# Second-layer memory keys and values projected between the layers, with the first norm on VectorE alone

## Chip, cores and metric

The kernel runs on the 8 cores of one Trainium2 chip. Each core loads its own slice of the inputs and computes 128 of the 1,024 output rows; nothing is exchanged between cores. The metric is device microseconds of the slowest core, the median over runs.

## The reference

Two layers of an encoder with 1,024 tokens of width 1,024. Layer 0 uses windowed grouped attention, layer 1 dilated attention in three groups; both also attend with 4 heads to 256 memory tokens, whose keys and values come from a weight matrix of the layer's own:

```python
for i in range(DEPTH):                       # DEPTH = 2
    q, k, v, mq, gate = split_proj(einsum('bld,de->ble', x, w_in[i]), SPLIT)
    o_mix = mixer_a(...) if i == 0 else mixer_b(...)
    mk, mv = split(einsum('bmd,de->bme', mem, w_mkv[i]), 2)     # 4 heads x 128 each
    o_mem = softmax(mq @ mk.T * 128 ** -0.5) @ mv
    y = concat([o_mix, o_mem]) * silu(gate)
    x = layer_norm(ALPHA * x + einsum('ble,ed->bld', y, w_out[i]), ln_g[i], ln_b[i])
```

## The kernel before

Every matmul operand is held as a high and a low half; one product of 128x128 weights is three matmuls (L1045 high-high, L1046 high-low, L1047 low-high). A weight piece is 128x1024 words (512 KB). It goes through three engines: SyncE loads it into one of three `raw` buffers (`load_piece`, L832), ScalarE casts the high half into a ring slot (`weight_high`, L1489), VectorE subtracts to make the low half (`weight_low`, L1768), and TensorE may then use it. The load of piece n waits in SyncE's queue until VectorE has split piece n-3. The ring `w_ops` has three slots, so the cast of piece n waits until TensorE has used up the piece that had the slot before; in the second layer a fourth slot (`w_spare`) is added.

Every engine runs one instruction stream that the program writes out by hand: for each step T of a layer it looks up in a few tables what is due at T. `UNITS_A` is the table of the first layer. It begins with 16 memory units, a key (`mk`) and a value unit (`mv`) for each of 4 heads and each of 2 layers, two steps each, every one 8x3 matmuls of 256 columns. The eight of the second layer go out to DRAM (`spill_memory`) and come back at the end of the layer. After a value unit the 256 columns are transposed (L1176, two transposes, a "fill"). Then follow 8 units for memory queries and gates (`mq`, `g`) from step `MEM_AT`, which need all eight x chunks, and from `GROUPS_AT` the attention groups, which need the other eight (`REST`). The x chunks are 344 KB each: SyncE loads them (`load_x`, at step 3(k-1)), ScalarE casts the high half at step 7+3k (`tokens_at`, L1621), GpSimd makes the low half (L989).

On ScalarE the order inside a step is: transposed values, bank out (`unit_out`), operand cast, x chunk, weight cast. On VectorE: transposed values, softmax and gate work, weight low, operand low.

The output projection of the first layer takes 16 weight pieces (m), 8 for each half of the columns, over 6 token tiles (five of 128 tokens, the last of 48). The last three pieces are held, and the tiles are finished one after another in the order 0, 1, 2, 3, 5, 4. A finished tile is added to x (`add_branch`), gets its statistics and moments on VectorE, its 1/deviation on GpSimd (`deviation`, L1003), is centred and scaled by g on VectorE (`norm_scaled`, L1990), multiplied by 1/deviation on ScalarE (L1671), shifted by b on GpSimd (`shifted`, L1009), transposed on TensorE (`tokens_turned`, L1280) and split into the second layer's operand (`tokens_high` L1651, `tokens_low` L1768). The transposes use two banks in turn, each of which is free when VectorE has made the low half of what was in it. The last tile of 48 tokens takes a way of its own: its lower half goes from ScalarE (`last_tile_out`, L1688) by a DMA (`join_last`) to VectorE. Then the second layer begins with project(UA, ...), which is placed ahead of the last two transposes.

Of the kernel before, what the change touches and what calls it, by code (L numbers as in the profile page):

```python
# [79 lines left out]
X_AT, X_EVERY = 7, 3  # L80
REST_AT, REST_EVERY = 34, 3
# [3 lines left out]
MEM_KV_STEPS, MEM_STEPS, GROUP_STEPS = 8, 8, 32  # L85
# [6 lines left out]
EARLY_HEADS, EARLY_TILES = 6, 2  # L92
LAG_MASK, LAG_EXP, LAG_NORM, LAG_T, LAG_PT, LAG_PV, LAG_Y = 1, 1, 2, 3, 4, 5, 6
# [12 lines left out]
def first_layer():  # L106
# [139 lines left out]
for _i in range(MEM_HEADS):  # L246
    for _layer in range(DEPTH):
        FILLS[MEM_KV_STEPS * _i + 4 * _layer + 6] = (_layer, _i, 2 * _i, 2, P)
for _u in range(KV):
    _s = GROUPS_AT + GROUP_STEPS * _u  # L250
    for _at, _t, _n, _rows in ((11, 0, 4, P), (13, 4, 4, P)):
        FILLS[_s + _at] = (None, _u, _t, _n, _rows)
# [14 lines left out]
PIECES_OUT_A = 16  # L267
FIRST_OUT_A = PIECES_A
FIRST_B = FIRST_OUT_A + PIECES_OUT_A
# [63 lines left out]
def encoder(nc, x_cols, x_rows, mem_cols, weights, rope_cos, rope_sin, own_cos, own_sin, mask_near,  # L333
            mask_far, mask_own, sink, ln_g, ln_b, identity, out):
    ctx = ExitStack()
    with ctx:
# [34 lines left out]
        mem_v = kv[:, 2 * L:4 * L].rearrange("p (h a t d) -> p h a t d", h=MEM_HEADS, a=2, t=2)  # L371
        b_v = kv[:, 4 * L:B_KV].rearrange(
# [5 lines left out]
        b_mq = q_ops[:, 6 * DH:6 * DH + 2 * HALF].rearrange("p (a n) -> p a n", a=2)  # L378

# [76 lines left out]
        mem_dram = nc.dram_tensor("mem_scratch", [MEM_HEADS, P, 2, 2, MEM], F32, kind="Internal").ap()  # L456
# [28 lines left out]
        mem_out = [sem("mem_out0"), sem("mem_out1")]  # L485
        mem_back = sem("mem_back")
# [10 lines left out]
        ln_rows = sem("ln_rows")  # L497
# [64 lines left out]
        for t in range(TOKEN_TILES):  # L562
# [14 lines left out]
        x_first_b = x_no["x1", TOKEN_TILES - 1, 1] + 1  # L577
        fill_last = {}
        for step, (layer, i, t, n, _) in FILLS.items():
            fill_last[layer, i] = max(fill_last.get((layer, i), -1), x_no["fill", step])  # L580

        def value_unit(U):

            unit = UNITS[U]
            if U >= UA:
                j = HEAD_JOB[unit.index]
                return x_no["values", HEAD_JOB[unit.index - 1], 1] if unit.index else None
            order = [(layer, i) for i in range(MEM_HEADS) for layer in range(DEPTH)] + [
                (None, u) for u in range(KV)]
            place = order.index(unit.index if unit.kind == "mv" else (None, unit.index))  # L590
            return fill_last[order[place - 1]] if place else None

        def k_place(kind, index):

            if kind == "mk":
                layer, i = index
# [155 lines left out]
        def job_b(j):  # L752
            return TILES_A + j
# [1564 lines left out]
```

## Time and profile before

| | |
|---|---|
| median of 2 runs | 1043.5 us (1042.51 to 1044.49) |
| the profiled execution | 1026.26 us, slowest core's span 1024.4 us (cores 1021.9 to 1024.4) |
| TensorE busy | 995.9 us, 97% of the span, 6164 matmuls |
| VectorE, ScalarE, GpSimd busy | 684.2, 470.2, 57.0 us |
| DMA | 120.69 MB, mean 118 GB/s; 228, 286 and 251 GB/s in the first three fortieths |

TensorE is busy nearly throughout. The places where it stands idle are the start, the change of layers near 640 to 690 us and the end; what the change is worth is read there. Each row of the timeline gives start, duration, engine, line, operation, operands, and, in brackets, the idle time before it and what ended it. Matmuls overlap, so the pace is the distance between starts, not the duration.

### The profile page before, as it was taken

The numbers are of one execution on the slowest core, as the hardware profiler recorded it, in microseconds if no ns is written. First come the engines' busy times: TensorE is split into PE (matmuls) and PEld (weight loads), VectorE is DVE, ScalarE is ACT, GpSimd is POOL, SyncE is SP. The second block draws the span as 40 slices with busy tenths as digits, with TensorE's granted clock in tenths as the row PEclk, the third lists the DMA queues.
The fourth block names the chain that finished last, engine by engine and source line by source line (L and its number), as shares of the span: only waits on it lengthen the run. The fifth ranks groups of instructions, "written<-read, shape, count | busy, mean of one in ns | idle before, by whom it ended". The sixth has DMA issues, their size and how long they took to land.

```text
span 1024.4 us, 16575 instructions; the slowest of 8 cores (1021.9 to 1024.4 us)
## 1 busy us (share of the span) xinstructions
PE 995.9 (97%) x6164; PEld 926.2 (90%) x6164; DVE 684.2 (67%) x1602; ACT 470.2 (46%) x975; POOL 57.0 (6%) x51
## 2 busy tenths in 40 slices
PE   5999999999999999999999999979999999999997
PEld 5999989999999899989987777779999999999985
DVE  4546666867676767657764243767777777777787
ACT  5745543543444344425444111355554555455553
POOL 0421000000000000000000000610000000000000
PEclk9999999999999999999999999989999999999999
DMA  8993212111111111111235662254455444544453
GB/s 228 286 251 102 77 56 60 59 55 56 56 56 57 64 53 56 56 55 42 84 106 184 206 208 80 90 172 145 129 160 163 147 142 148 160 127 124 124 166 123
DMA packets 38928, 120.69 MB, mean 118 GB/s; under 512 B 4560, under 2 KB 7888, under 8 KB 38848
## 3 DMA queue, kind: packets, MB, share of 16 engines
q1 hardware_dynamic: 38848, 119.63, 38.3%
q8 instruction: 50, 0.82, 0.3%
q14 instruction: 30, 0.25, 0.1%
HBM read 108.34 MB, written 11.08 MB: 117 GB/s over the span
## 4 chain that ended last, share of the span: by engine, by line
PE 90%; DVE 3%; DMA 3%; POOL 2%; ACT 1%; issue 1%; SPq 0%; DVEq 0%; ACTq 0%; POOLq 0%
PE proj L1045 20%; PE proj L1047 19%; PE proj L1046 19%; PE out L1047 4%; PE out L1046 4%; PE out L1045 4%; PE scores L1045 3%; PE scores L1047 3%; PE scores L1046 3%; PE turn L1127 3%; DMA raw<-weights 1%; PE out L1409 1%; POOL work L1009 1%; PE out L1153 1%; PE turn L1368 1%
## 5 line engine op out<-in xcount | busy, mean ns | idle before, releaser
L1045 PE MATMUL proj<-ops,w_ops 128*128 128x344 f32 (+2 forms) x1024 | 338.9, 331 | 10.9 <-DVE ops L1768 10.3
L1047 PE MATMUL proj<-ops,w_ops 128*128 128x344 f32 (+2 forms) x1024 | 333.5, 326 | 0.0
L1046 PE MATMUL proj<-ops,w_ops 128*128 128x344 f32 (+2 forms) x1024 | 332.5, 325 | 0.0
L1768 DVE SCALAR_TENSOR_TENSOR w_ops<-raw,w_ops 128x1024 fp32r<-128x1024 f32 (+1 forms) x133 | 162.4, 1223 | 123.0 <-ACT w_ops L1489 117.7
L1045 PEld LDWEIGHTS proj<-ops,w_ops 128*128 128x128 f32 x1024 | 194.0, 189 | 17.4 <-issue 9.9
L1046 PEld LDWEIGHTS proj<-ops,w_ops 128*128 128x128 f32 x1024 | 194.2, 190 | 5.3
L1047 PEld LDWEIGHTS proj<-ops,w_ops 128*128 128x128 f32 x1024 | 193.7, 189 | 5.7
L1489 ACT CAST w_ops<-raw 128x1024 fp32r<-128x1024 f32 (+1 forms) x132 | 137.8, 1046 | 113.6 <-PE scores L1216 33.6
L1562 ACT CAST ops<-turn 128x448 fp32r<-128x448 f32 (+3 forms) x96 | 35.5, 383 | 91.5 <-PE turn L1127 91.2
L1587 ACT ACTIVATE work<-work,soft 128x385 f32<-128x385 f32 (+2 forms) x96 | 56.8, 592 | 35.2 <-DVE soft L1801 32.3
L1793 DVE COPY work<-sinks_neg 128x1 f32<-128x1 f32 (+1 forms) x72 | 10.7, 149 | 84.9 <-PE scores L1047 84.9
L1768 DVE SCALAR_TENSOR_TENSOR ops<-turn,ops 128x448 fp32r<-128x448 f32 (+5 forms) x108 | 47.5, 453 | 15.0 <-ACT ops L1562 10.6
L1127 PE MATMUL turn<-ident,work 128*128 128x128 f32 (+2 forms) x276 | 45.9, 272 | 0.8 <-DVE work L1813 0.8
L1045 PE MATMUL proj<-w_ops,ops 128*128 128x512 f32 (+1 forms) x120 | 45.1, 376 | 1.5 <-DVE p_ops L1768 1.5
L1046 PE MATMUL proj<-w_ops,ops 128*128 128x512 f32 (+1 forms) x120 | 44.4, 370 | 0.0
L1045 PE MATMUL proj<-ops,kv 128*128 128x344 f32 x128 | 43.5, 340 | 0.8 <-issue 0.8
L1047 PE MATMUL proj<-w_ops,ops 128*128 128x512 f32 (+1 forms) x120 | 44.1, 367 | 0.0
L1801 DVE CUSTOM_DVE_ANT_0 work<-scores,masks,sinks_neg 128x384 f32<-128x384 f32 (+1 forms) x72 | 43.7, 607 | 0.1
L1813 DVE TENSOR_SCALAR work<-work,soft 128x384 f32<-128x384 f32 (+2 forms) x96 | 40.2, 418 | 3.4
L1493 ACT COPY stage<-proj 128x344 f32<-128x344 f32 (+2 forms) x80 | 36.6, 457 | 10.8 <-PE proj L1047 10.5
L1047 PE MATMUL proj<-ops,kv 128*128 128x344 f32 x128 | 41.4, 323 | 0.0
L1046 PE MATMUL proj<-ops,kv 128*128 128x344 f32 x128 | 41.2, 322 | 0.0
(204 smaller groups left out, 1911.9 us busy)
## 6 DMA issues: line engine op xcount, KB each, us to landing
raw<-weights SPq DMA_DIRECT2D x151, 512.0 KB, 4.1
work<-weights SPq DMA_DIRECT2D x14, 512.0 KB, 4.3
y_scratch<-work SPq DMA_DIRECT2D x16, 344.0 KB, 2.3
stage<-y_scratch SPq DMA_DIRECT2D x16, 344.0 KB, 3.2
work<-x_cols SPq DMA_DIRECT2D x8, 344.0 KB, 7.5
work<-x_rows SPq DMA_DIRECT2D x1, 2560.0 KB, 14.4
x_scratch<-work SPq DMA_DIRECT2D x5, 512.0 KB, 2.6
mem_scratch<-kv SPq DMA_DIRECT2D x8, 256.0 KB, 5.8
```

Source lines behind the costliest of these rows:

```text
L1045: nc.tensor.matmul(dst, l[0], r[0], start=start, stop=False, **kw)
L1046: nc.tensor.matmul(dst, l[0], r[1], start=False, stop=False, **kw)
L1047: return nc.tensor.matmul(dst, l[1], r[0], start=False, stop=stop, **kw)
L1127: mm = nc.tensor.transpose(at_bank, a_s[n % 3][0:m, 1 + col:1 + col + P], ident[0:m, 0:m])
L1489: nc.scalar.copy(w_of(n)[:, 0, cols], raw_of(n)[:, cols]).then_inc(w_hi, 1)
L1493: return nc.scalar.copy(dst, src)
L1562: cp = nc.scalar.copy(high, src)
L1587: nc.scalar.activation(s, s, ACT.Exp, bias=low[0:m, n % 4:n % 4 + 1], scale=-1.0, accum_out=zsum[0:m, n % 4:n % 4 + 1]).then_inc(exp_done, 1)
L1768: return nc.vector.scalar_tensor_tensor(out=dst, in0=a, scalar=1.0, in1=b, op0=ALU.mult, op1=op)
L1793: nc.vector.tensor_copy(s[0:m, 0:1], start)
L1801: nc.vector.tensor_tensor_reduce(s[0:m, 1:1 + keys], scores_b[0:m, col:col + keys], what, 1.0, start, ALU.add, ALU.min, low[0:m, n % 4:n % ...
L1813: nc.vector.tensor_scalar(p, p, z, None, ALU.mult).then_inc(p_done, 1)
```

## The change

The eight memory units of the second layer leave the first layer's table: the memory phase has 16 steps in place of 32, and so the x chunks are due at step 2+2k in place of 7+3k and are loaded at step 2(k-1). Their low halves are made by VectorE, ahead of the weight low half of the same step, and no longer by GpSimd. The spill to DRAM and the way back go.

In their place the memory columns are loaded a second time at the end of the first layer, as two further pieces of weights (`FIRST_COLUMNS`, numbered between output pieces 12 and 13), followed by eight pieces of second-layer memory weights (`FIRST_MEM` on). TensorE runs them as `late_piece(0)` to `late_piece(7)`: four key pieces of 24 matmuls with 256 columns, four value pieces of 12 matmuls with 512 columns that need no transposes. The first five share the spare slot one after another, the next three take the slots of the held output pieces. The tiles are finished in the order 5, 0, 1, 2, 3, 4. The norm is centred, scaled and shifted by VectorE alone; GpSimd keeps only the power for 1/deviation. The last tile is normed in two halves.

```diff
-X_AT, X_EVERY = 7, 3
-REST_AT, REST_EVERY = 34, 3
...
-MEM_KV_STEPS, MEM_STEPS, GROUP_STEPS = 8, 8, 32
+X_AT, X_EVERY = 2, 2
+REST_AT, REST_EVERY = 20, 3
...
+MEM_KV_STEPS, MEM_STEPS, GROUP_STEPS = 4, 8, 32
...
-        for layer in range(DEPTH):
-            s = MEM_KV_STEPS * i + 4 * layer
-            add("mk", (layer, i), s, (MEM,))
-            add("mv", (layer, i), s + 2, (MEM,))
+        add("mk", i, MEM_KV_STEPS * i, (MEM,))
+        add("mv", i, MEM_KV_STEPS * i + 2, (MEM,))
...
-FIRST_B = FIRST_OUT_A + PIECES_OUT_A
...
+FIRST_COLUMNS = FIRST_OUT_A + PIECES_OUT_A - HELD
+FIRST_MEM = FIRST_OUT_A + PIECES_OUT_A + MEM_COLUMNS
+MEM_PIECES = 2 * MEM_HEADS
+FIRST_B = FIRST_MEM + MEM_PIECES
...
+def out_piece(m):
+    return FIRST_OUT_A + m + (MEM_COLUMNS if m >= PIECES_OUT_A - HELD else 0)
+def out_splits(m):
+    if m + AHEAD == PIECES_OUT_A - HELD - 1:
+        return [out_piece(m + AHEAD), FIRST_COLUMNS]
+    if m + AHEAD == PIECES_OUT_A - HELD:
+        return [FIRST_COLUMNS + 1, out_piece(m + AHEAD)]
+    return [out_piece(m + AHEAD)] + [FIRST_MEM] * (m + AHEAD == PIECES_OUT_A - 1)
...
+TILE_SPLITS = [[], [1], [2], [3], [4], [5, 6]]
+TILE_SPLITS = [[FIRST_MEM + j for j in due] for due in TILE_SPLITS]
...
+        last_slots = [spare_slot] + [out_piece(PIECES_OUT_A - HELD + i) % RING for i in range(HELD)]
...
+        def slot_of(n):
+            if n >= FIRST_MEM:
+                j = n - FIRST_MEM
+                return spare_slot if j < MEM_PIECES - RING_B else last_slots[(j - MEM_PIECES) % RING_B]
+            if FIRST_COLUMNS <= n < FIRST_COLUMNS + MEM_COLUMNS:
+                return RING_B + n - FIRST_COLUMNS
+            return n % RING
...
-                load_piece(FIRST_OUT_A + m + AHEAD + RAW)
-            load_piece(FIRST_B + RAW)
...
+                for n in [out_piece(AHEAD)] if m == 0 else out_splits(m):
+                    load_piece(n + RAW)
+            join_last(1)
+            for i, t in enumerate(TILE_ORDER):
+                sp.wait_ge(*normed(t, 1))
                 nc.sync.dma_start(x1_dram[t * P:t * P + n_tokens(t)], rows[0:n_tokens(t), t, :]
...
-            for k in range(2 * KC):
-                pool.wait_ge(xT_hi, k + 1)
-                nc.gpsimd.tensor_tensor(x_split(1, k), x_source(k), x_split(0, k).bitcast(F32),
-                                        ALU.subtract).then_inc(xT_lo, 1)
...
-            def shifted(t):
-                pool.wait_ge(ln_rows, t + 1)
-                nc.gpsimd.tensor_tensor(rows[:, t, :], rows[:, t, :], b_row, ALU.add).then_inc(ln_done, 1)
...
+            for n, t in enumerate(TILE_ORDER):
+                deviation(n, t, n_tokens(t))
...
-                order = [*range(TOKEN_TILES - 2), TOKEN_TILES - 1, TOKEN_TILES - 2]
...
+                for n, t in enumerate(TILE_ORDER):
...
+                        if n == 0:
+                            pe.wait_ge(w_lo, out_piece(m) + 1)
...
+                    if n >= 1:
+                        late_piece(n - 1)
+                    if n >= 2:
+                        tokens_turned(TILE_ORDER[n - 2])
+                tokens_turned(TILE_ORDER[-2])
+                late_piece(TOKEN_TILES - 1)
+                late_piece(TOKEN_TILES)
+                tokens_turned(LATE)
+                late_piece(TOKEN_TILES + 1)
                 for T in range(2):
                     project(UA, UNITS_B[0], 1, T)
-                tokens_turned(TOKEN_TILES - 2)
-                tokens_turned(TOKEN_TILES - 1)
...
+            def late_piece(j):
+                pe.wait_ge(w_lo, FIRST_MEM + j + 1)
+                w = w_of(FIRST_MEM + j)
+                if j < 2:
+                    pe.wait_ge(added, TOKEN_TILES + j + 1)
+                elif j < MEM_HEADS:
+                    pe.wait_ge(late_lo, j - 1)
+                elif j == MEM_HEADS:
+                    pe.wait_ge(late_lo, MEM_HEADS - 1)
+                    pe.wait_ge(added, TOKEN_TILES + 3)
...
-                if n == FIRST_B:
+                if n == FIRST_MEM:
...
-                elif n >= RING:
+                elif n == FIRST_COLUMNS:
+                    act.wait_ge(s_ready, TILES_A)
+                elif before_in_slot(n) is not None:
                     act.wait_ge(*used[before_in_slot(n)])
...
+                last_tile_out(1)
+                for n in range(1, TOKEN_TILES - 1):
+                    late_high(n - 1)
+                    for piece in TILE_SPLITS[n]:
+                        weight_high(piece)
+                    if n >= 2:
+                        tokens_high(TILE_ORDER[n - 2])
+                for piece in TILE_SPLITS[TOKEN_TILES - 1]:
+                    weight_high(piece)
+                tokens_high(TILE_ORDER[-3])
+                tokens_high(TILE_ORDER[-2])
+                weight_high(FIRST_B - 1)
                 weight_high(FIRST_B)
...
+                tokens_high(LATE)
+                weight_high(FIRST_B + 1)
                 own_tokens(0)
-                tokens_high(TOKEN_TILES - 1)
+                late_high(MEM_HEADS)
+                late_high(MEM_HEADS + 1)
                 own_tokens(1)
-                for n in range(1, AHEAD_B):
-                    weight_high(FIRST_B + n)
+                weight_high(FIRST_B + 2)
+            def late_high(n):
+                act.wait_ge(late_used, n + 1 if n < MEM_HEADS else MEM_PIECES)
+                src, high, _ = late_ends(n)
+                nc.scalar.copy(high, src).then_inc(late_hi, 1)
...
+                    for k in tokens_at(T):
+                        dve.wait_ge(xT_hi, k + 1)
+                        less(x_split(1, k), x_source(k), x_split(0, k)).then_inc(xT_lo, 1)
...
+                    moments(n, t, n_tokens(t), TOKEN_TILES + n + 1)
+                    if t == LATE:
+                        weight_low(TILE_SPLITS[n][0])
+                    if n > 0:
+                        normalise_tile(t, parts)
+                    if 1 <= n < TOKEN_TILES - 1:
+                        late_split_low(n - 1)
+                        for piece in TILE_SPLITS[n]:
+                            weight_low(piece)
+                    if n == 1:
+                        normalise_tile(TILE_ORDER[0], 1)
+                    if n >= 2 and t != LATE:
+                        tokens_low(TILE_ORDER[n - 2])
+                weight_low(TILE_SPLITS[-1][1])
+                tokens_low(TILE_ORDER[-3])
+                tokens_low(TILE_ORDER[-2])
...
+            def normalise_tile(t, parts):
+                r = rows[0:n_tokens(t), t, :]
+                norm_scaled(PLACE[t], r, t, n_tokens(t), 0, parts)
+                norm_shifted(PLACE[t], NORM_PLACE[t], r, t, n_tokens(t), 0, parts)
...
+            def late_split_low(n):
+                dve.wait_ge(late_hi, n + 1)
+                src, high, low_half = late_ends(n)
+                less(low_half, src, high).then_inc(late_lo, 1)
...
```

What stands on SyncE behind the first three pieces that wait for a split (x_cols are the x chunks, weights the pieces), before:

```order
L832 DMA raw<-weights 128x1024 x3
L837 DMA work<-x_cols 128x688
L832 DMA raw<-weights 128x1024
L837 DMA work<-x_cols 128x688
L832 DMA raw<-weights 128x1024 x2
L837 DMA work<-x_cols 128x688
```

and in the change (the x chunks are chunks 1 to 5 here):

```order
L896 DMA raw<-weights 128x1024 x3
L901 DMA work<-x_cols 128x688
L896 DMA raw<-weights 128x1024
L901 DMA work<-x_cols 128x688
L896 DMA raw<-weights 128x1024
L901 DMA work<-x_cols 128x688
L896 DMA raw<-weights 128x1024
L901 DMA work<-x_cols 128x688
```

Now an x chunk stands behind every single piece; before, every third place for an x chunk passed to a second piece.

On ScalarE around the end of the output projection (w_ops are casts of pieces, masks<-scores is the last tile's way out), before:

```order
L1489 CAST w_ops<-raw 128x1024 x5
L1489 CAST kv<-raw 128x1024
L1671 ACTIVATE work<-work,rstd 128x1024 x2
L1651 CAST ops<-turn 128x4x128 x2
L1671 ACTIVATE work<-work,rstd 128x1024
```

and in the change (q_ops<-raw are the memory columns, the three w_ops behind them are output pieces 13 to 15, the first kv<-raw is the piece of `late_piece(0)`):

```order
L1546 CAST w_ops<-raw 128x1024 x2
L1546 CAST q_ops<-raw 128x1024 x2
L1546 CAST w_ops<-raw 128x1024 x3
L1546 CAST kv<-raw 128x1024
L1747 COPY masks<-scores 96x512
L1737 CAST kv<-scores 128x256
L1546 CAST kv<-raw 128x1024
```

The last tile's way out has moved up behind the first late piece, and the columns stand between pieces 12 and 13.

On VectorE for one tile in the middle (tile 2; turn are transposed tokens), before:

```order
L1967 SCALAR_TENSOR_TENSOR work<-work,proj 128x512
L1973 BN_STATS stats<-work 128x6
L1978 BN_AGGR mv<-stats 128x2
L1981 TENSOR_SCALAR mv<-mv 128x1
L1768 SCALAR_TENSOR_TENSOR ops<-turn,ops 128x4x128 x2
L1990 SCALAR_TENSOR_TENSOR work<-work,mv,stage 128x1024
```

and in the change:

```order
L2034 SCALAR_TENSOR_TENSOR work<-work,proj 128x512
L2040 BN_STATS stats<-work 128x6
L2045 BN_AGGR mv<-stats 128x2
L2048 TENSOR_SCALAR mv<-mv 128x1
L2057 SCALAR_TENSOR_TENSOR work<-work,mv,stage 128x1024
L2068 SCALAR_TENSOR_TENSOR work<-work,rstd,stage 128x1024
L1827 SCALAR_TENSOR_TENSOR kv<-scores,kv 128x256
L1827 SCALAR_TENSOR_TENSOR kv<-raw,kv 128x1024
L1827 SCALAR_TENSOR_TENSOR ops<-turn,ops 128x4x128 x2
```

Three instructions have come in between the moments and the transposed tokens: the shift, a late unit's low half and a late piece's low half.

## Rows read from the trace of the kernel before

**Rows 1.** PE timeline at the start: start, duration, what; 256-column matmuls

```profile
19.19 0.28 PE L1046 MATMUL proj<-ops,w_ops 128*128 128x256 f32 x1
19.31 0.28 PE L1047 MATMUL proj<-ops,w_ops 128*128 128x256 f32 x1
```

**Rows 2.** Chain of waits, first 70 us: a fill, and the first memory query

```profile
23.92 0.22 PE turn L1176 x2
...
61.11 0.16 PE proj L1045
```

**Rows 3.** SP timeline: issues of piece 6 (L832) and x chunks (L837)

```profile
17.47 0.43 SPq L837 DMA_DIRECT2D work<-x_cols  x1
19.29 0.33 SPq L832 DMA_DIRECT2D raw<-weights  x1
19.66 0.43 SPq L837 DMA_DIRECT2D work<-x_cols  x1
```

**Rows 4.** DMA issued in 8 to 18 us, by line: count, size, median us to landing

```profile
work<-x_cols SPq DMA_DIRECT2D x1, 344.0 KB, 6.9
```

**Rows 5.** DMA issues of the whole span, the same columns

```profile
raw<-weights SPq DMA_DIRECT2D x151, 512.0 KB, 4.1
...
stage<-y_scratch SPq DMA_DIRECT2D x16, 344.0 KB, 3.2
work<-x_cols SPq DMA_DIRECT2D x8, 344.0 KB, 7.5
...
masks<-masks SPq DMA_DIRECT2D x2, 96.0 KB, 2.2
```

**Rows 6.** Stretches: busy of PE, PEld, DVE, ACT, POOL, then clock, DMA share, GB/s

```profile
30.00:60.00 30.00, 30.00 (x257) 30.00 (x256) 16.67 (x20) 21.03 (x37) 12.22 (x7) 1.00 1.00 278
```

**Rows 7.** ACT and DVE timelines at the start: weight cast, x cast, low half

```profile
37.75 0.77 ACT L1621 CAST ops<-work 128x688 fp32r<-128x688 f32 x1
38.42 1.05 ACT L1489 CAST w_ops<-raw 128x1024 fp32r<-128x1024 f32 x1
...
24.05 1.22 DVE L1768 SCALAR_TENSOR_TENSOR w_ops<-raw,w_ops 128x1024 fp32r<-128x1024 f32 x1 [1.84 <-ACT w_ops L1489]
```

**Rows 8.** PE timeline at the change of layers: idle rows and the 512-column pace

```profile
636.18 0.39 PE L1045 MATMUL out<-w_ops,ops 128*128 128x512 f32 x1
636.41 0.39 PE L1046 MATMUL out<-w_ops,ops 128*128 128x512 f32 x1
...
654.82 1.09 PE L1280 MATMUL turn<-ident,work 128*128 128x128 f32 x8 [0.78 <-POOL work L1009]
...
667.67 1.09 PE L1280 MATMUL turn<-ident,work 128*128 128x128 f32 x8 [2.77 <-POOL work L1009]
671.22 1.16 PE L1280 MATMUL turn<-ident,work 48*128 48x48 f32 x8 [2.46 <-DVE ops L1768]
673.24 0.62 PE L1045 MATMUL proj<-ops,kv 128*128 128x344 f32 x1 [0.85 <-issue]
```

**Rows 9.** The view of rows 6, two stretches after the idle time

```profile
674.00:676.00 2.00, 2.00 (x9) 2.00 (x8) 0.36 (x1) 2.00 (x3) 0.00 (x0) 0.50 0.00 0
676.00:678.00 2.00, 2.00 (x14) 2.00 (x13) 2.00 (x3) 1.86 (x3) 0.00 (x0) 0.98 0.03 2
```

**Rows 10.** DVE, POOL and ACT timelines at the change of layers

```profile
637.14 0.69 DVE L1967 SCALAR_TENSOR_TENSOR work<-work,out 128x512 f32<-128x512 f32 x1 [0.75 <-PE out L1047]
...
638.92 1.28 DVE L1990 SCALAR_TENSOR_TENSOR work<-work,mv,stage 128x1024 f32<-128x1024 f32 x1
...
643.08 2.34 DVE L1990 SCALAR_TENSOR_TENSOR work<-work,mv,stage 128x1024 f32<-128x1024 f32 x1
...
647.59 1.29 DVE L1768 SCALAR_TENSOR_TENSOR ops<-turn,ops 128x512 fp32r<-128x512 f32 x2 [0.28 <-ACT ops L1651]
...
639.13 1.50 POOL L1003 TENSOR_TENSOR rstd<-mv,power 128x1 f32<-128x1 f32 x1 [100.36 <-DVE mv L1981]
...
657.41 0.56 ACT L1688 COPY masks<-scores 96x512 f32<-96x512 f32 x1
```

More of the change, by code:

```diff
@@ L246 @@
 for _i in range(MEM_HEADS):
-    for _layer in range(DEPTH):
-        FILLS[MEM_KV_STEPS * _i + 4 * _layer + 6] = (_layer, _i, 2 * _i, 2, P)
+    FILLS[MEM_KV_STEPS * _i + 6] = ("mv", _i, 2 * _i, 2, P)
 for _u in range(KV):
@@ L561, in encoder @@
                     count("A", T, ("odd", due[2]))
-        for t in range(TOKEN_TILES):
+        for t in TILE_ORDER:
             for g in range(2):
@@ L587, in value_unit @@
                 return x_no["values", HEAD_JOB[unit.index - 1], 1] if unit.index else None
-            order = [(layer, i) for i in range(MEM_HEADS) for layer in range(DEPTH)] + [
-                (None, u) for u in range(KV)]
-            place = order.index(unit.index if unit.kind == "mv" else (None, unit.index))
+            order = [("mv", i) for i in range(MEM_HEADS)] + [("v", u) for u in range(KV)]
+            place = order.index((unit.kind, unit.index))
             return fill_last[order[place - 1]] if place else None
@@ L1174, in a_values_turned @@
                 for c in range(n):
-                    first = c * P if layer is not None else (t0 + c) * P
+                    first = c * P if kind == "mv" else (t0 + c) * P
                     mm = nc.tensor.transpose(bank[0:size, c * P:(c + 1) * P],
@@ L1540, in split_high @@
                     act.wait_ge(*free)
-                if unit.kind == "k" and layer == 0 and unit.index == 0:
-                    for b in range(2):
-                        act.wait_ge(mem_out[b], 64)
                 if layer == 1 and unit.half == 0:
@@ L1565, in fill_high @@
             def fill_high(T):
[L1566 removed]
+                kind, i, t, n, size = FILLS[T]
                 key = ("fill", T)
                 act.wait_ge(t_ready, x_no[key] + 1)
[L1569 to L1570 removed]
+                free = slot_free(kind, i, pv_done, pv_through)
                 if free is not None:
                     act.wait_ge(*free)
[L1574 to L1577 removed]
+                slot = 0 if kind == "mv" else (i + 1) % 2
                 nc.scalar.copy(a_v[0:size, slot, 0, t:t + n, :].rearrange("p t d -> p (t d)"),
@@ L1821, in fill_low @@
             def fill_low(T):
-                layer, i, t, n, size = FILLS[T]
+                kind, i, t, n, size = FILLS[T]
                 key = ("fill", T)
-                slot = layer if layer is not None else (i + 1) % 2
+                slot = 0 if kind == "mv" else (i + 1) % 2
                 v = [a_v[0:size, slot, h, t:t + n, :].rearrange("p t d -> p (t d)") for h in range(2)]
@@ L2266, in weight_pieces @@
                                           for e in order[2 * m:2 * m + 2]], axis=1))
+    at = FIRST_COLUMNS
+    pieces[at:at] = [mem_cols.reshape(P, KC * MEM)[:, i * D:(i + 1) * D] for i in range(MEM_COLUMNS)]
+    pieces += [tile(w_mkv[1], i * DH) for i in range(MEM_HEADS)]
+    pieces += group(w_mkv[1], [(MEM_HEADS + i) * DH for i in range(MEM_HEADS)])
     for j, (kind, h) in enumerate(B_BLOCKS):
```

240 lines of the change are left out of this document (114 added, 126 removed).

## The prediction

> **What bounds the kernel now.** TensorE is busy for 97% of the span, so I looked for the places where it is not, in the timeline of that engine, and then for what those places wait for. At the start it waits for memory columns, which the change leaves alone. After that it runs without a gap: 256-column matmuls start 0.12 us apart [rows 1], so a memory unit of 24 takes 2.9 us, and the first memory query starts at 61.1 us [rows 2]. At the change of layers it stands idle four times, 0.78 + 2.77 + 2.46 + 0.85 = 6.9 us, for the norm's way over VectorE, ScalarE and GpSimd [rows 8], and comes back at half clock: 9 matmuls in 2 us at 0.50 against 14 at 0.98 [rows 9], 2.7 us long from 673.24 on, which costs 1.2 us. So 8.1 us are there to be covered by work moved to this place. The price is paid where the work is taken from, the first 60 us, where the DMA engines are full (share 1.00, 278 GB/s [rows 6]) while TensorE never waits.
>
> My sum is made against the profiled execution, 1026.3 us. The median of the two runs shown is 1043.5, 17.2 us longer; I add the same difference to the median.
>
> **What TensorE loses and gets.** Out of the first layer go eight units (8 x 2.88 = 23.0 us) and four fills of 0.22 us [rows 2]: 23.9 us, so with nothing late the first memory query would start at 61.1 - 23.9 = 37.2 us. Between the layers come four key pieces (96 matmuls at 0.12 = 11.5 us) and four value pieces (48 with 512 columns at 0.23 us [rows 8] = 11.0): 22.6 us. By itself this saves 1.3 us.
>
> **The start.** The first memory query needs all eight x chunks. In the new order SyncE issues a piece and behind it an x chunk; that piece waits for a low half on VectorE, and ScalarE now casts the x chunk before the next weight of its step. So a loop closes. A low half lets SyncE issue a piece, 0.37 us later the x chunk [rows 3]; it lands L later; ScalarE casts it and, 0.67 us after that start, a weight of 1.05 us; VectorE makes the low half, 1.22 us [rows 7]; that low half lets SyncE issue again. With 0.1 us of hand-overs the loop takes L + 3.4 us and brings two pieces, for which TensorE needs 5.8. It therefore binds as soon as L is over 2.4 us. Before, a chunk was asked for ten steps (14 us) ahead of its cast; now it is four steps, and the issue itself comes late in them.
>
> Chunk 1 is issued as before at 17.47 us behind the same three pieces and lands 6.9 us later [rows 3, 4], at 24.4, five us after the second unit, with whose end its step comes up, is done (19.3 [rows 1]). Up to here nothing differs from the trace. Chunks 3, 5 and 7 follow at L + 3.4 each, and behind chunk 7 stand its cast (0.77) and its low half (0.9, between the sizes seen), with hand-overs 1.8 us. For L: a piece alone lands after 4.1 us [rows 5]; the chunk's 344 KB behind it take 1.3 us at 278 GB/s, less the 0.37 of its later issue, 5.0; the even chunks run through the same loop in between and have transfers under way, so I take 5.2. Then the query starts at 24.4 + 3 x 8.6 + 1.8 = 52.0 us, **14.9 us late**. From below L is bounded by 3.2 us, where a transfer of this size has nothing ahead of it [rows 5]: 46.0 us, 8.8 late. From above by 7.5, the median of the eight chunks with full DMA engines [rows 5]: 58.9 us, 21.7 late. I keep near the lower of the two because the loop asks for 0.88 MB in 4.3 us, 204 GB/s, well under the 278.
>
> After this wait, about ten us long, TensorE should restart at half clock, which I price as at the change of layers: 1.2 us (bounds 0 and 2.4). Everything behind is paced by TensorE up to 630 us, so the delay is carried whole. The second half of x, in steps of 1.9 us, is asked for early enough and I cost it at nothing; its cover is 61 us of queries and gates. The low halves moved from GpSimd to VectorE (0.9 us each) find VectorE idle for nearly half of this stretch [rows 6], and cost only what chunk 7 shows.
>
> The Trainium skill has a rule for L, in DMA: Bandwidth & Descriptors, section Anatomy of one DMA: about 2 us fixed and the bytes at 436 GB/s, fitted on GpSimd's DMA path. By it piece and chunk land 4.0 us after the piece's issue, L is 3.65, an estimate, and the query would start at 47.4 us. For 512 KB it gives 3.2 us; this trace has 4.1.
>
> **The change of layers.** Four places, in order, counted from the end of output piece 12. (1) The columns are numbered between pieces 12 and 13, but lie in no ring slot; so piece 13 (number 63) falls in the slot of piece 12 (number 60), where before it took one that was free since piece 10. Piece 13's cast waits for TensorE's last matmul with 12: 1.05 + 1.22 + 0.15 = 2.4 us idle, and as pieces 14 and 15 come 1.15 us apart while the 48-token tile uses one in 0.92, 0.5 more: 2.9. (2) The load of the first late piece waits for the split of piece 13 and takes 4.1 us, to 6.5; ScalarE stands at its cast until 7.6, and behind it is the last tile's way out, 0.56 us [rows 10], then a DMA of 2.2 us [rows 5] and two additions of 0.7: 12.0 us. TensorE has finished tiles 5 and 0 by 9.9 and late_piece(0) wants tile 5's bank: 2.1. (3) VectorE now has per tile 1.8 us up to the moments, 3.1 for the norm (the power on GpSimd takes 1.50, the two passes 1.28 each), 0.4 for the late unit, 1.15 for a weight and 1.25 for transposed tokens, 7.7 us [rows 10], against TensorE's 4.15 + 2.9 + 0.9 = 8.0. It starts 3.2 us behind and gains 0.3 per tile: late pieces 1 and 2 come 0.45 and 1.05 us late, 1.5 together. (4) After the last tile TensorE has a late piece and one transpose (3.7 us); the next transpose wants tile 2's bank, whose low half stands on VectorE behind moments, weight, both norm halves and another weight: 7.5. **3.8 us idle.** The late pieces 5 and 6 stand behind it and can't fill it. The norm of the last tile itself is covered.
>
> Sum 10.3 us; bounds 4.0 (only the last, if the engines catch up) and 13. Half a clock price, 0.6. Without GpSimd's pass VectorE's scaling should take 1.28 and not 2.34 us [rows 10]; that is in the 7.7 already. Spill and way back (8 + 2 DMAs) lie beside work before and cost nothing; 10 loads of 512 KB come instead, in a stretch where the DMA engines are mostly idle.
>
> **Sum.** -23.9 + 14.9 + 1.2 + 22.6 + 10.3 + 0.6 - 8.1 = **+17.6 us**: 1043.9 against 1026.3, and 1061 against the median of 1043.5, 1.7% more. About 2%, 20.9 us, is what a measurement of this kernel can tell from no change.
>
> **Rivals.** (B) Slower by over 2%: the chunks land as late as in the trace, L at 7.5 us. For it: chunk 1 takes 6.9 us at a time when the loop has not begun to run full [rows 4], and all eight cores load at once; against: less is asked for. It decides from L = 6.3 on (3 x 1.1 us more give 20.9); at 7.5 the sum is +24.4, 1068. (C) Chunks land as the y transfers do, in 3.2 us: the query at 46.0, sum +11.5, 1055. The skill's DMA rule above points this way, with 1057 by its figure. (D) The change does what the new order of TensorE's work suggests: chunks are there in time, all 8.1 us are covered: -1.3 - 8.1 = -9.4, 1034. For it: TensorE does not wait anywhere in this stretch now, though the DMA engines are full [rows 6]; against: L would have to be under 2.4, below every row for such a size. A rival that it does nothing at the change of layers is inside my sum: 8.1 us of idle time go and 10.9 come.
>
> **Chances.** Forecast (L from 4.3 to 6.3, slower but within 2%) 0.45, B 0.36, C 0.13, D 0.06. Slower by over 2% is B, 0.36; faster by over 2% would need 20.9 us where only 9.4 can be had, 0.01, for what I do not see; within 2% the rest, 0.63. The range goes from 1041 to 1071: at the top stand the upper bounds of the loop and of the change of layers together (17.6 + 6.8 + 2.7 = 27.1), at the bottom most of C and the sum read on the profiled execution's level, 1044, as two runs and one profile do not tell at which level the next will lie.
>
> **What would show it.** ScalarE's x casts (128x688) waiting for the DMA from chunk 1 on, low halves of weights two by two 8 to 9 us apart, and the first 344-column matmul at 50 to 54 us with a wait for VectorE of about 10 us. At the change of layers a wait of 2.4 us at the first matmuls of the 48-token tile, one of 4 us at a transpose, no pass of 2.3 us on VectorE. I am wrong if the x casts don't wait, or if the span between first query and output projection grows.

## Result, and the profile after

The changed kernel takes 1063.67 us (median of 11 runs, 1061.68 to 1082.63) against 1042.82 (10 runs, 1027.45 to 1044.67): 20.9 us or 2.0% more by the medians. The ratio of the undisturbed runs is 1.0258 (95% 1.0183 to 1.0332), which leaves open on which side of 2% it lies; it is raised by two runs of the kernel before that lie near 1027.5 us, while the other eight are near 1043 (two levels, explained below). The forecast was 1061, range 1041 to 1071. On two of the three other chips on which the experiments ran, the change was run too and took 1047.7 against 1028.3 and 1046.65 against 1027.45, 19.4 and 19.2 us more.

The spans of four of the eight cores in the profiled execution:

```profile
core 2: 1060.6 us, clock 0.961
...
core 4: 1038.9 us, clock 0.986
core 5: 1041.0 us, clock 0.986
core 6: 1059.1 us, clock 0.959
```

Six cores are near 1059, two near 1040. The reason stands in the granted clock. Two stretches of core 2 and one of core 5, with columns as in [rows 6]:

```profile
688.00:847.00 159.00, 159.00 (x897) 152.68 (x896) 104.45 (x211) 76.85 (x141) 4.98 (x8) 0.81 0.45 136
847.00:1000.00 153.00, 153.00 (x984) 145.82 (x984) 115.29 (x252) 80.29 (x159) 4.55 (x6) 1.00 0.46 138
```

```profile
687.00:847.00 160.00, 160.00 (x1017) 151.98 (x1016) 117.51 (x234) 86.30 (x157) 6.63 (x9) 1.00 0.49 152
```

TensorE is busy without a gap on both, but core 2 gets 0.81 of its clock for 160 us and does fewer matmuls in them (897 against 1017 records). By these counts that costs it about 18 us; the spans of cores 2 and 5 lie 19.6 us apart. The same kernel therefore has levels some 17 to 20 us apart, and so has the kernel before, whose profile lies 16.6 below its median. Its profile has no such stretch, so that it is the same thing there is not shown. It fits that one of the ten executions of the kernel before with only its norm changed (an experiment below) has cores 2 and 3 at 1045.0 and 1046.8 us with a mean clock of 0.96, the others at 1024.5 to 1028.4. For the forecast's own steps I read core 5, which has none and is also the core that the rows ahead of the prediction come from.

TensorE's waits on core 5 from 30 to 700 us (what was waited for, us in all, times, longest):

```profile
PE proj L1074 <- issue: 7.0, 1, 7.0
PE turn L1334 <- DVE ops L1827: 4.0, 1, 4.0
PE scores L1243 <- DVE w_ops L1827: 3.6, 2, 2.4
PE scores L1074 <- DVE work L2031: 2.6, 1, 2.6
PE proj L1074 <- DVE w_ops L1827: 1.8, 2, 1.1
...
```

And where they lie, from TensorE's timeline: the first memory query; output piece 12 on the 48-token tile (no wait), then pieces 13 and 14; the first late piece; tile 3's transposes:

```profile
47.20 0.62 PE L1074 MATMUL proj<-ops,w_ops 128*128 128x344 f32 x1 [7.05 <-issue]
621.62 0.40 PE L1243 MATMUL scores<-w_ops,p_ops 128*96 128x512 f32 x1
...
624.69 0.47 PE L1243 MATMUL scores<-w_ops,p_ops 128*96 128x512 f32 x1 [2.45 <-DVE w_ops L1827]
627.01 0.74 PE L1243 MATMUL scores<-w_ops,p_ops 128*96 128x512 f32 x1 [1.14 <-DVE w_ops L1827]
637.31 0.55 PE L1074 MATMUL scores<-q_ops,kv 128*128 128x256 f32 x1 [2.60 <-DVE work L2031]
677.24 1.55 PE L1334 MATMUL turn<-ident,work 128*128 128x128 f32 x8 [4.00 <-DVE ops L1827]
```

These answer to [rows 2] and [rows 8]. The same core before, at output piece 12 on the same tile:

```profile
632.23 0.40 PE L1215 MATMUL scores<-w_ops,p_ops 128*96 128x512 f32 x1
```

With the query at 60.95 before (the chain's row of [rows 2] is its second matmul; on the other cores it starts at 59.3 to 59.9), the span of core 5 divides so, with output piece 12 taken at the row shown above:

| core 5, us | before | after | difference | forecast |
|---|---|---|---|---|
| start to first memory query | 60.95 | 47.20 | -13.8 | -23.9 + 14.9 = -9.0 |
| from there to output piece 12 | 571.3 | 574.4 | +3.1 | +1.2 |
| from there to the end | 392.2 | 419.4 | +27.2 | 22.6 + 10.3 + 0.6 - 8.1 = +25.4 |
| span | 1024.4 | 1041.0 | +16.6 | +17.6 |

The loop at the start, in ScalarE's x casts of chunks 1, 3, 5 and 7, all of which wait for the DMA, and the landing of the chunks:

```profile
22.68 0.77 ACT L1670 CAST ops<-work 128x688 fp32r<-128x688 f32 x1 [3.23 <-DMA work<-x_cols]
...
29.99 0.77 ACT L1670 CAST ops<-work 128x688 fp32r<-128x688 f32 x1 [2.17 <-DMA work<-x_cols]
...
37.64 0.77 ACT L1670 CAST ops<-work 128x688 fp32r<-128x688 f32 x1 [1.27 <-DMA work<-x_cols]
...
45.43 0.76 ACT L1670 CAST ops<-work 128x688 fp32r<-128x688 f32 x1 [1.31 <-DMA work<-x_cols]
```

```profile
work<-x_cols SPq DMA_DIRECT2D x7, 344.0 KB, 4.4
```

The turns are 7.3, 7.7 and 7.8 us, on average 7.6: a landing L of 4.2 us and the 3.4 of the loop. The clock behind the wait, to be read beside [rows 9]:

```profile
47.00:53.00 6.00, 5.80 (x20) 5.83 (x21) 1.33 (x2) 0.14 (x1) 0.00 (x0) 0.50 0.74 217
53.00:60.00 7.00, 7.00 (x45) 6.99 (x45) 1.60 (x4) 3.19 (x7) 0.00 (x0) 0.97 0.51 105
```

Six microseconds at 0.50, the lower of the two levels, where the forecast priced 2.7. VectorE's norm passes at the change of layers, against the 2.34 us of [rows 10]:

```profile
L2068 DVE SCALAR_TENSOR_TENSOR work<-work,rstd,stage 128x1024 f32<-128x1024 f32 x4 | 5.1, 1285 | 1.8 <-POOL rstd L1039 1.8
L2057 DVE SCALAR_TENSOR_TENSOR work<-work,mv,stage 128x1024 f32<-128x1024 f32 x4 | 5.1, 1284 | 0.0
```

### The profile page after: what moved, and what is told of

It reads as the page before. It is cut to its first block, busy times and chain, and to the rows that moved or that the text cites. A ratio compares the mean times of both kernels' runs of the same rounds, so it can differ in the third digit from the quotient of the medians.

```text
span 1060.6 us, 16430 instructions; the slowest of 8 cores (1038.9 to 1060.6 us)
## 1 busy us (share of the span) xinstructions
PE 1017.8 (96%) x6108; PEld 943.6 (89%) x6108; DVE 696.5 (66%) x1625; ACT 463.6 (44%) x962; POOL 20.5 (2%) x30
## 4 chain that ended last, share of the span: by engine, by line
PE 89%; DVE 4%; DMA 4%; issue 1%; ACT 1%; POOL 0%; SPq 0%; DVEq 0%; ACTq 0%
PE proj L1074 19%; PE proj L1076 18%; PE proj L1075 18%; PE out L1076 4%; PE out L1075 4%; PE out L1074 4%; PE scores L1074 3%; PE scores L1076 3%; PE scores L1075 3%; PE turn L1156 3%; DMA work<-x_cols 2%; DVE w_ops L1827 1%; PE out L1464 1%; PE turn L1424 1%; PE out L1182 1%
## 5 line engine op out<-in xcount | busy, mean ns | idle before, releaser
L1074 PE MATMUL proj<-ops,w_ops 128*128 128x344 f32 (+2 forms) x960 | 323.8, 337 | 20.8 <-DVE ops L1827 9.8
L1076 PE MATMUL proj<-ops,w_ops 128*128 128x344 f32 (+2 forms) x960 | 318.1, 331 | 0.0
L1075 PE MATMUL proj<-ops,w_ops 128*128 128x344 f32 (+2 forms) x960 | 317.5, 331 | 0.0
L1827 DVE SCALAR_TENSOR_TENSOR w_ops<-raw,w_ops 128x1024 fp32r<-128x1024 f32 (+1 forms) x128 | 155.0, 1213 | 107.5 <-ACT w_ops L1546 101.7
L1074 PEld LDWEIGHTS proj<-ops,w_ops 128*128 128x128 f32 x960 | 185.0, 193 | 27.1 <-issue 17.3
L1075 PEld LDWEIGHTS proj<-ops,w_ops 128*128 128x128 f32 x960 | 185.3, 193 | 5.3
L1076 PEld LDWEIGHTS proj<-ops,w_ops 128*128 128x128 f32 x960 | 184.9, 193 | 5.7
L1546 ACT CAST w_ops<-raw 128x1024 fp32r<-128x1024 f32 (+1 forms) x127 | 132.5, 1046 | 113.8 <-PE turn L1244 36.5
L1074 PE MATMUL proj<-w_ops,ops 128*128 128x512 f32 (+1 forms) x120 | 45.2, 377 | 3.9 <-DVE p_ops L1827 3.9
L1074 PE MATMUL proj<-ops,kv 128*128 128x344 f32 x128 | 45.1, 352 | 0.0
L1076 PE MATMUL proj<-ops,kv 128*128 128x344 f32 x128 | 43.1, 337 | 0.0
L1075 PE MATMUL proj<-ops,kv 128*128 128x344 f32 x128 | 43.0, 336 | 0.0
L1074 PE MATMUL out<-w_ops,ops 128*128 128x512 f32 x104 | 42.4, 408 | 0.0
L1075 PE MATMUL out<-w_ops,ops 128*128 128x512 f32 x104 | 42.3, 407 | 0.0
```

Source lines behind the costliest of these rows:

```text
L1074: nc.tensor.matmul(dst, l[0], r[0], start=start, stop=False, **kw)
L1075: nc.tensor.matmul(dst, l[0], r[1], start=False, stop=False, **kw)
L1076: return nc.tensor.matmul(dst, l[1], r[0], start=False, stop=stop, **kw)
L1546: nc.scalar.copy(w_half(n, 0, cols), raw_of(n)[:, cols]).then_inc(w_hi, 1)
L1827: return nc.vector.scalar_tensor_tensor(out=dst, in0=a, scalar=1.0, in1=b, op0=ALU.mult, op1=op)
```

## Experiments

The experiments ran on three chips, and each compares with the kernel before on its own chip: 1028.8 us for the first four, 1028.3 for the change once more, the three repairs, the fillers ahead of both halves and the stop, 1027.45 for the others. The change itself was not run on the first of these chips. Where I read stretches of a trace, the core has no stretch at 0.81 unless it is said.

**The start: an x chunk asked for one place earlier.**

```diff
-                    if T == X_EVERY * (k - 1):
+                    if T == max(0, X_EVERY * (k - 2)):
```

> The change, with each x chunk asked for one place earlier: chunk k stands on SyncE behind the piece of the step pair before its own. Loop theory: in the change a chunk is issued by the low half two pieces ahead of its cast, so two pieces share one turn of 7.6 us (x casts of odd chunks at 20.6, 28.1, 35.7, 43.4 us on core 4), more than TensorE's 5.8. One place earlier, three pieces share a turn, 2.5 us a piece against TensorE's 2.9: the first memory query starts at 38 to 41 us instead of 45.2 to 47.5, its wait falls from 6.6 to under 2 us, and a core that keeps its clock ends 5 to 8 us earlier, at 1031 to 1036 us. Rival, the DMA engines are the limit: the chunks only wait longer in the engines, L grows from 4.2 to 6 us or more, and the query stays at 44 us or later.

1043.25 us. The landing of the chunks and TensorE's wait on core 4:

```profile
work<-x_cols SPq DMA_DIRECT2D x7, 344.0 KB, 8.4
```

```profile
45.01 0.62 PE L1074 MATMUL proj<-ops,w_ops 128*128 128x344 f32 x1 [4.20 <-issue]
```

On that core of the change the same row said 4.4 us, and the query came at 45.20. The 38 to 41 us expected for the query and the 1031 to 1036 us are missed, and the rival's sign is there: the landing has doubled, and the DMA engines are 0.91 busy in 30 to 40 us, against 0.75. The query comes at 42.5 to 45.5 us over the cores instead of 45.2 to 49.9. But those two kernels ran on different chips, and that hides part of the gain: the time is 14.5 us over the kernel before, where the change itself is 19.2 and 19.4 over it on its two chips. The run with the three repairs, below, has the same edit on a chip with a run of the change, and there opening the loop is worth about 5 us. So the loop was there, and behind it stands the next limit, by these signs the DMA engines.

**Output pieces 13 to 15 in their old slots.**

```diff
...
-            return n % RING
+            return (n - MEM_COLUMNS if n > FIRST_COLUMNS else n) % RING
```

> The change, with output pieces 13 to 15 put back in the ring slots that they had before (13 takes the slot of piece 10, not of piece 12). Theory: the waits of 2.45 and 1.16 us of the 48-token tile go, and with them most of the half-clock matmuls behind them (about 1.5 us); the first late piece still waits 2.5 us for the last tile's way out, whose DMA takes 4.5 us. From piece 12's end to the first late piece 15.4 us become 10.5, and a core that keeps its clock ends about 5 us earlier, at 1034 to 1036 us. Rival: ScalarE's cast of the first late piece, which stands ahead of the last tile's way out, now holds it up; the first late piece waits 5 to 6 us and the gain is under 1.5 us.

1041.67 us. TensorE on core 5, piece 15 and the first late piece:

```profile
624.80 0.47 PE L1243 MATMUL scores<-w_ops,p_ops 128*96 128x512 f32 x1 [0.62 <-DVE w_ops L1827]
...
632.66 0.36 PE L1074 MATMUL scores<-q_ops,kv 128*128 128x256 f32 x1 [2.53 <-DVE work L2031]
```

The 3.6 us at pieces 13 and 14 have become 0.62 at piece 15, and the first late piece still waits 2.5. From piece 12 to the second layer's first projection it is 62.7 us against 67.4 on core 5 of the change: 4.7 us gained (63.2 against 67.6 in the mean of the eight cores). So stall (1) was the shared slot, and stall (2) does not come from it.

**Tile 3's transposes behind the sixth late piece** (on VectorE tile 2's low halves move ahead of the seventh piece's):

```diff
-                tokens_turned(TILE_ORDER[-2])
                 late_piece(TOKEN_TILES - 1)
+                tokens_turned(TILE_ORDER[-2])
...
-                weight_low(TILE_SPLITS[-1][1])
                 tokens_low(TILE_ORDER[-3])
+                weight_low(TILE_SPLITS[-1][1])
```

> The change, with the sixth late piece ahead of the transposes of tile 3 on TensorE, and tile 2's low halves ahead of the seventh late piece's on VectorE. Theory: the 4.0 us at the transposes of tile 3 are only an order of work, so they go, and the half clock behind them (about 1 us): a core that keeps its clock ends 4 to 5 us earlier, at 1034 to 1037 us. Rival: VectorE is full there, and what is late next (tile 3's low halves, or the last tile's norm, 1.3 us later) takes the wait back: gain under 1.5 us, with a wait of 2.5 us or more at the last tile's transposes.

1042.67 us. All that is left near that place:

```profile
678.13 0.50 PE L1074 MATMUL scores<-w_ops,q_ops 128*128 128x512 f32 x1 [0.41 <-DVE w_ops L1827]
```

67.4 became 62.1 us on core 5, 5.3 gained, partly because stall (2) was shorter on this core (1.2 us instead of 2.6); over the eight cores 67.6 became 62.5. The 4.0 us are gone on all of them: stall (4) was the order of work.

**The norm on VectorE, by itself, in the kernel before.**

```diff
-                if t < TOKEN_TILES - 1:
-                    shifted(t)
...
-                    nc.scalar.mul(rows[:, t, :], rows[:, t, :], rstd[:, t:t + 1]).then_inc(ln_rows, 1)
...
+                    if t < TOKEN_TILES - 1:
+                        norm_shifted(t, t, rows[0:m, t, :], m, 0)
```

> The kernel before, with the first norm on VectorE alone (one part of the change by itself): ScalarE's multiplication and GpSimd's shift go, VectorE does both in one pass of 1.28 us. Theory: no pass of 2.34 us is left on VectorE, GpSimd keeps only the powers, but VectorE now has 1.75 + 1.28 + 1.28 + 1.29 and about 0.45 us of waiting for the power, 6.05 us a tile against TensorE's 5.05; TensorE's idle time at the change of layers, 6.9 us before, is 5 to 9 us and the time the same within 3 us. Rival: the detour over ScalarE and GpSimd was the whole delay; the 0.8 + 2.8 us that TensorE waited for GpSimd go, and a core that keeps its clock ends 3 us or more earlier than 1023.5 us.

1028.55 us, ratio 1.0001 (0.9991 to 1.0012). TensorE's waits on core 0 at the change of layers:

```profile
PE turn L1278 <- DVE ops L1763: 6.3, 3, 3.5
PE proj L1043 <- issue: 0.8, 1, 0.8
```

The waits for GpSimd are gone and the same time, 6.3 + 0.8 us against 6.9 [rows 8], is now waited for VectorE. This part of the change neither gives nor takes.

**The change once more, on a second chip.**

> The change itself once more, unaltered, so that what follows has it on the same chip. In its first profile six cores had a stretch of about 160 us at a granted clock of 0.81 behind the change of layers (687 to 847 us on core 2) and ended near 1059 us, two had none and ended at 1039 and 1041. Theory A, the stretch belongs to the chip and the moment: here, where the kernel before was mostly at 1028 us, the change comes to 1042 to 1046 us. Theory B, every stop of TensorE of some us brings it, and the change has two long ones (7 us ahead of the first memory query, 4 us at a transpose) where the kernel before has one place: it comes to 1060 us or more in most runs here too.

1047.7 us (1045.91 to 1076.72), all eight spans between 1041.2 and 1044.1 in its profile: nearer to theory A, though two of its six runs lie at 1061 and 1077. The query starts at 48.4 to 51.1 us there, the chunks land in 4.7 to 5.6 us (medians of the cores), against 4.2 to 4.9 in the first profile.

**The three repairs together.**

> The change with the three repairs together: x chunks one place earlier (1 to 2 us; the transfers queue, 8.6 us to landing against 4.6), output pieces in their old ring slots (5.8 us from the end of piece 12 to the second layer), the sixth late piece ahead of tile 3's transposes (4.9 us). If they lie behind each other they add up: 12 us, a core that keeps its clock ends at 1027 to 1030 us, and the time is that of the kernel before within 5 us. If they share their gain (the later two stalls are waits of the same VectorE, which lags behind once TensorE comes earlier), new waits for VectorE of 2 us or more appear between late pieces, and the gain is 6 to 9 us.

1033.51 us, 14.2 under the change on that chip and 5.2 over the kernel before. From piece 12 to the projection 57.9 us on core 5 against 67.4: 9.5, nearly the sum of 4.7 and 5.3. The other 4.7 of the 14.2 us are left for the start, where the query comes earlier by even more. Here it is on core 1, in the change on this chip and in this run:

```profile
49.83 0.62 PE L1074 MATMUL proj<-ops,w_ops 128*128 128x344 f32 x1 [6.94 <-issue]
```

```profile
44.27 0.62 PE L1074 MATMUL proj<-ops,w_ops 128*128 128x344 f32 x1 [3.67 <-issue]
```

On the four cores without a stretch it comes at 43.0 us against 49.7, in the mean. The other four cores had a stretch at 0.81 in its profile.

**Fillers in TensorE's wait** (with the three repairs; 20 after the sixth and 20 after the seventh chunk):

```diff
+                        for chunks, count in ((6, 20), (7, 20)):
+                            pe.wait_ge(xT_lo, chunks)
+                            for _ in range(count):
+                                nc.tensor.matmul(OB[1][:, 0:MEM], xT[:, 0, 0, 0:P], xT[:, 0, 0, P:P + MEM],
+                                                 start=True, stop=True)
                         pe.wait_ge(xT_lo, KC)
```

> As the run with the three repairs, with 40 matmuls of 256 columns on data that is there already put into TensorE's wait ahead of the first memory query (20 after the sixth x chunk's low half, 20 after the seventh's), into a bank that nobody reads; they compute nothing that is used. If TensorE's idle time is what costs the clock, the granted clock stays at 1.00 in 40 to 50 us, the first query's unit runs at full pace and the time falls by 2 to 3 us; and if the stretches at 0.81 follow idle time, those that begin near 55 us (seen on two cores with x one place earlier, 16 us longer) are gone. If the fillers only delay the query, it starts later by 1 us or more and nothing is gained.

1037.85 us. The fillers stood ahead of both halves of the query's unit; the second 40, behind the wait, cost 5.0 us. Once only:

> The three repairs with the fillers once: in the run before, the memory query's unit has two halves and the 40 fillers ran ahead of both, so that TensorE did 5.0 us of useless matmuls ahead of the second. Theory: with them once, the 5 us go (1037.9 becomes 1033), and as the granted clock stays at 1.00 behind the wait, the stretch from the first query to output piece 13, 574 to 577 us with the repairs and 574.3 with the second fillers taken off, stays near 574.5: 1 to 2 us under the three repairs alone, 1031 to 1033 us. Rival: idle time is not what costs there; the time is that of the three repairs alone, 1033.5, or more.

1033.97 us, 6.5 over the kernel before, where the repairs alone were 5.2 over it on their chip. On core 5:

```profile
47.00:53.00 6.00, 6.00 (x41) 5.98 (x40) 0.90 (x2) 1.21 (x3) 0.00 (x0) 1.00 1.00 210
```

41 matmuls where the change has 20 in the same six microseconds. Compared row by row behind the query, the change has lost 2.9 us against the kernel before after eight microseconds and no more for the next 450; with the fillers it is 0.3. So half clock costs 2.6 to 2.9 us there. Core 5 is at the upper end: read the same way, over the first 60 matmuls behind the query, the eight cores of the change have lost 1.8 to 2.9 us, 2.2 in the mean, and with the fillers 0.1 or less. It did not show in the time, as the fillers delay the query by as much: on core 2 the last low half is ready at 45.6 and the query starts at 47.8.

**A stop by itself, in the kernel before.**

```diff
+                if k == KC - 1:
+                    for i in range(6):
...
+                        nc.gpsimd.memset(q_ops[:, 0:2 * D].bitcast(F32), 0.0).then_inc(slow, 1)
+                    pool.wait_ge(slow, 6)
```

> The kernel before with nothing but a stop of TensorE ahead of the first memory query: six memsets of 2048 columns on GpSimd (about 11 us) ahead of the last x chunk's low half, so that the query waits until about 67 us instead of starting at 59.7, a stop of 7 to 9 us like the one that the change has there. Price of a stop by itself: its length and the matmuls at half clock behind it, 1.2 us by the prediction and 2.8 to 3.1 us by what the change loses between the first query and output piece 12; so 8 to 12 us, 1036 to 1040 us. If stops also bring the long stretches at 0.81, some runs lie 16 us higher still, with the stretch beginning within some 10 us behind the query, more often than with the kernel before.

1038.07 us, 9.8 more. On core 5:

```profile
70.74 0.62 PE L1052 MATMUL proj<-ops,w_ops 128*128 128x344 f32 x1 [9.96 <-POOL ops L996]
```

```profile
72.00:74.00 2.00, 2.00 (x8) 2.00 (x8) 0.00 (x0) 0.00 (x0) 0.00 (x0) 0.50 0.80 322
74.00:76.00 2.00, 2.00 (x14) 2.00 (x14) 0.00 (x0) 0.00 (x0) 0.00 (x0) 0.99 0.02 8
```

The query comes 9.8 us later and 1.6 more are lost at half clock: a stop is paid in full, 11.1 us of span here, and no stretch at 0.81 came with it in the profile. Over the eight cores the waits are 8.2 to 10.0 us and the loss behind them 1.6 to 2.9 us, the least behind the longest wait. So the price of a restart varies from core to core, and these runs show no order by the length of the stop.

**x chunks two places earlier** (with repairs and fillers, `k - 3` in place of `k - 2`).

> As the run with the fillers once, with the x chunks two places earlier instead of one. Theory, DMA engines: once the loop is open, the transfers queue (8.6 us to landing at 0.8 to 0.9 of the engines); asking still earlier moves the x chunks ahead of pieces that are not needed yet, so the first query starts at most 1 to 2 us earlier, and TensorE waits for pieces before it; the time is the same within 2 us. If the place in SyncE's queue is still what delays the chunks, the query starts 3 us or more earlier, at 38 to 40 us, and the time falls as much.

1032.19 us, 1.8 less than with one place and still 4.7 over the kernel before, the best version of the change found. The last low half is ready 2.0 us earlier (mean of five cores). That is within the 1 to 2 us expected with the DMA engines as the limit. Cores 0 and 1 had a stretch at 0.81, which began here at 32 us, though TensorE did not stop ahead of the query (its last wait before, 2.1 us, ended at 27.4):

```profile
30.00:32.00 2.00, 2.00 (x20) 2.00 (x18) 2.00 (x3) 1.52 (x3) 0.00 (x0) 0.96 0.93 284
32.00:34.00 2.00, 2.00 (x17) 2.00 (x16) 0.66 (x1) 0.94 (x1) 0.00 (x0) 0.81 1.03 281
```

**The x low halves back on GpSimd, and the change on the same chip.**

> The change with one part undone: the low halves of the x chunks back on GpSimd. By the prediction VectorE has room for them and they stand beside the loop (the low half of the weight waits for ScalarE's cast, 1.05 us, while the x low half takes 0.9), so only the last chunk shows: 1.7 us on GpSimd against 0.9, the first query 0.8 us later or not at all; the time is that of the change within 2 us. Rival: the x low half is in the loop; without it a turn is 1 us or more shorter, the query starts 3 us or more earlier.

> The change itself on the chip of these three runs, to read them against: 1042 to 1048 us, or some 17 us more where a stretch at 0.81 falls into the run.

1049.75 against 1046.65 us, 3.1 more where at most 2 were expected. The query comes 1.2 us later in the mean of the cores (50.5 against 49.3). The turns of the loop are 8.0 us against 7.7 to 8.8 on core 0: the x low half is not in the loop. So 1.2 of the 3.1 us lie ahead of the query, where the last low half takes 1.6 to 1.8 us on GpSimd and 0.9 on VectorE. The rest lies mainly at the wait of the first late piece (3.5 and 3.7 us on cores 0 and 5, against 1.9 and 1.5), for which the last tile's DMA takes 4.3 and 5.6 us there, against 3.8 and 4.3; why it does is open. In the change on this chip the slowest core ends at 1045.0 and the fastest at 1040.8; before they lay 2.5 us apart.

## Why the prediction was right, and where not

**The sum.** 17.6 us forecast, 16.6 on core 5. On the other chips, where the query starts up to 4 us later than on core 5, it is 19.2 and 19.4. On the chip of the verdict, 20.9 by the medians. That the sum came so near is in part luck: by the table the start came out 4.8 us better than forecast, the restart and the change of layers 1.9 and 1.8 worse, and these cancel. So is the nearness of 1063.67 to 1061: the 17.2 us added for the level were taken over without a cause, and on the other two chips the change took 1047.

**The loop at the start** is what holds the query, by the mechanism forecast: x casts wait for the DMA from chunk 1 on, two pieces a turn, the wait in front of the query 6.4 to 7.7 us. The failed term is "14.9 us late": core 5 measured 10.0. Of the 4.8 us, 3.0 are L (4.2 in place of 5.2, three turns), 1.7 that chunk 1, issued at 17.48 as forecast, landed after 5.2 and not 6.9 us. The tail, 1.8 us from the last cast's start to the query, was met. By the prediction's own division (forecast from L = 4.3, C below) core 5 lies just in C's part, the second chip with 4.7 to 5.6 in the forecast's. The query itself, at 47.2 us, and its wait, 7.0 us, were outside the 50 to 54 and the 10 that were named as signs. The rule of the Trainium skill (DMA: Bandwidth & Descriptors, section Anatomy of one DMA) gave 47.4 us for the query, and 47.20 came; its L of 3.65 was too short by 0.5, and the later landing assumed for chunk 1 made that up.

**"Restart at half clock, 1.2 us"** was mis-sized: 3.1 (2.9 of it in the first eight microseconds), and 2.2 at the restart in the mean of the cores. I took the price from a single place, where the clock came back after 2.7 us [rows 9]; on core 5 of the change it took six. By the letter one sign of being wrong came with it, as the span between first query and output projection grew; almost all of that growth is this restart. At the change of layers the same term was 0.6, and what is left of 27.2 after 22.6, the stalls of 10.2 and the 8.1 covered is 2.5: three stops restart there.

**The change of layers.** Stalls forecast 2.9 + 2.1 + 1.5 + 3.8 = 10.3, measured 3.6 + 2.6 + 0 + 4.0 = 10.2. (1) and (4) are shown by the runs that take their causes away. In (2) the time was right but not the way: ScalarE was free at 629.7, and the way out, at 630.59, waited for TensorE's own tile, slowed by half clock; its DMA then took 4.3 us and not 2.2, beside three pieces:

```profile
raw<-weights SPq DMA_DIRECT2D x3, 512.0 KB, 5.8
masks<-masks SPq DMA_DIRECT2D x1, 96.0 KB, 4.3
```

(3) did not come on core 5: VectorE caught up. On cores 1, 2, 3 and 7 it was 0.6 us once.

**The norm** was forecast as neither gain nor loss beyond the 2.34 us pass; the run with it alone says 1.0001.

**The rivals.** B (L at 7.5) fell with L; C (3.2, query at 46.0) was nearer than the forecast (52.0) for the start alone, but its gain was spent on the clock and at the change of layers. D would have needed chunks in time. Not foreseen: that the cores differ by 4 us at the start and the slowest one counts, and the stretches at 0.81.

## What to carry to other kernels

Work taken from a stretch that covers loads uncovers them: price first what those loads do without the cover, as a loop (issue, landing, cast, release) with its turn against the pace of the engine that waits. Opening such a loop helps only until the next limit, here the DMA engines: 4.4 us of landing became 8.4, and about 5 us were gained. Measure such a gain on one chip: the change's first query starts at 47.1 us on one and at 49.5 and 49.3 on the others, in the mean of the cores. Add to a new stop of TensorE its restart at half clock, as a range taken from several cores: here 1.6 to 2.9 us behind stops of 6.4 to 10 us, without order by their length. Not every wait has one: behind the 0.62 us at piece 15 (old slots, core 5) the matmuls kept their pace of 0.23 us.

## What the runs showed of the hardware

The granted clock knows a level between 0.50 and 1.00: 0.81, for about 160 us at a time: in the change from 683 to 687 us up to 845 to 848, by the core, 32 to about 191 us in three of the experiments, always on both cores of a pair (0 and 1, 2 and 3, or 6 and 7), in the change with TensorE busy before, in and after it. It began 8 to 10 us behind the restart at 674 to 678 us, on both cores of a pair within half a microsecond, or 4 to 5 us behind one at 27 us; but other cores with the same restarts had none, and the artificial stop brought none in its profile. What sets it is open. The Trainium skill (TensorE: Matmul & The Clock Gate, section Seeing it yourself) names a current limiter that takes a whole die to 13/16 under dense work on several cores and holds it while the load lasts. The level agrees, 0.81; the rest does not, since cores 4 and 5 kept 1.00 beside 6 and 7, and the stretch ended with the load unchanged. The measurement decides.
